# One z tile of each group projected inside the chunk steps, and the backward states decayed on GpSimd

**Trace summary.** The page is one execution under the profiler, slowest core; times in us unless marked ns, Lnnn a source line. Parts: engine busy times, 40 slices in busy tenths (PEclk is TensorE's granted clock), DMA queues, the critical chain, the costliest instruction groups (busy, mean ns, idle before and its releaser), DMA issues.

```text
span 2032.6 us, 30535 instructions
## 1 busy us (share of the span) xinstructions
PE 1975.5 (97%) x10759; PEld 1570.2 (77%) x10759; DVE 1336.3 (66%) x2721; ACT 1062.1 (52%) x2578; POOL 1245.8 (61%) x823
## 2 busy tenths in 40 slices
PE   8999999999999999999998989899999999999998
PEld 4888877888887788877886868677777777777887
DVE  7547566475574765756646776797697597587553
ACT  5455455555455554544554255783674674585320
POOL 0556865867758677686673535574475476386572
PEclk8999999999999999999999999999999999999999
DMA  9111232222223222122225424464365365367531
GB/s 304 43 58 59 75 99 60 78 64 70 83 62 92 68 76 84 55 84 84 65 89 178 164 83 105 137 185 139 116 178 158 97 174 171 104 196 230 179 124 42
DMA packets 117591, 229.27 MB, mean 113 GB/s; under 512 B 22464, under 2 KB 55872, under 8 KB 117440
## 3 DMA queue, kind: packets, MB, share of 16 engines
q1 hardware_dynamic: 117440, 227.32, 36.9%
HBM read 199.42 MB, written 27.86 MB: 112 GB/s over the span
## 4 chain that ended last, share of the span: by engine, by line
PE 74%; POOL 9%; issue 5%; DVE 4%; ACT 4%; SPq 2%; DMA 2%; POOLq 0%; DVEq 0%; ACTq 0%
PE pp L683 26%; PE po L683 10%; PE pp_s L2438 10%; PE sp_ L746 4%; PE tp L756 4%; PE po L830 2%; POOL vv L2337 2%; POOL trunk L2347 2%; POOL w_lo_s L2048 2%; PE yo_p L2642 2%; PE pp_s L2642 2%; PE po L819 2%; PE st_p L2642 1%; PE fill L2642 1%; DMA w_raw_s<-in_b_w 1%
## 5 line engine op out<-in xcount | busy, mean ns | idle before, releaser
L683 PE MATMUL pp<-h_forms_hi,w_f 128*128 128x512 f32 x1576 | 516.1, 396 | 2.4 <-POOL w_f L572 2.4
L683 PEld LDWEIGHTS pp<-h_forms_hi,w_f 128*128 128x128 f32 x1576 | 296.2, 188 | 76.3 <-issue 8.1
L683 PE MATMUL pp<-h_forms_lo,w_f 128*128 128x512 f32 x788 | 307.5, 390 | 0.0
L572 POOL TENSOR_TENSOR w_f<-w_raw,w_f 128x512 fp32r<-128x512 f32 x154 | 199.0, 1310 | 154.4 <-ACT w_f L1026 154.4
L2438 PE MATMUL pp_s<-h_hi,w_hi_s 128*128 128x512 f32 x624 | 270.0, 433 | 9.8 <-DVE stage_s L3101 7.0
L1087 ACT ACTIVATE prob<-prob,mz 128x256 f32<-128x256 f32 (+2 forms) x384 | 169.9, 444 | 161.1 <-DVE mz L1334 161.0
L2438 PE MATMUL pp_s<-h_hi,w_lo_s 128*128 128x512 f32 x624 | 245.1, 393 | 0.0
L2438 PE MATMUL pp_s<-h_lo,w_hi_s 128*128 128x512 f32 x624 | 244.7, 392 | 0.0
L572 POOL TENSOR_TENSOR w_f<-w_f_raw,w_f 128x512 fp32r<-128x512 f32 x117 | 150.9, 1290 | 95.4 <-ACT w_f L1026 95.1
L683 PE MATMUL po<-h_forms_hi,w_f 128*128 128x512 f32 x632 | 209.3, 391 | 0.0
L683 PEld LDWEIGHTS pp<-h_forms_lo,w_f 128*128 128x128 f32 x788 | 148.3, 188 | 28.5
(11 more groups left out here) (564 smaller groups left out, 4417.6 us busy)
## 6 DMA issues: line engine op xcount, KB each, us to landing
w_raw<-in_a_w SPq DMA_DIRECT2D x80, 512.0 KB, 3.6
rw<-cum_rows SPq DMA_DIRECT2D x32, 1024.0 KB, 6.1
w_raw_s<-in_b_w SPq DMA_DIRECT2D x40, 512.0 KB, 4.5
ew<-exp_rows SPq DMA_DIRECT2D x64, 256.0 KB, 7.3
v<-in_ada_w SPq DMA_DIRECT2D x48, 256.0 KB, 3.0
qk<-merge_rows SPq DMA_DIRECT2D x42, 256.0 KB, 4.3
yT_b<-trunk SPq DMA_DIRECT2D x32, 256.0 KB, 2.3
stage_s<-yT_b SPq DMA_DIRECT2D x14, 512.0 KB, 4.7
```

The source lines that it names most:

```text
L572: return nc.gpsimd.tensor_tensor(out, x, hi.bitcast(F32), ALU.subtract)
L683: last = nc.tensor.matmul(bank, w[:, b], h[:, b], start=b == 0 and t == 0, stop=b == KS - 1 and t == 2)
```

**Old kernel.**

| | before |
|---|---|
| median of 3 runs | 2038.86 us |
| lowest, highest | 2035.43, 2040.41 us |
| profiled execution | 2034.4 us, its span 2032.6 us |
| TensorE matmul (PE) | 1975.5 us busy, 97% of the span |
| VectorE (DVE) | 1336.3 us, 66% |
| ScalarE (ACT) | 1062.1 us, 52% |
| GpSimd (POOL) | 1245.8 us, 61% |
| mean granted TensorE clock | 0.995 of full |
| chain that ended last | PE 74%, POOL 9%, issue 5%, DVE 4%, ACT 4% |

**Task.**

```python
def _ssd_mixer(h, w_in, conv_w, conv_b, dt_bias, a_log, d_skip, norm_w, w_out):
    proj = h @ w_in                       # z (2048 columns) | x, B, C (3072) | dt (64)
    z, xbc, dt_raw = split(proj)
    xbc = silu(conv5(xbc) + conv_b)       # depthwise, 5 taps along the sequence
    xs, bm, cm = split(xbc)               # 32 heads of 64; 4 groups of state size 128
    dt_f, dt_b = softplus(dt_raw + bias)  # per direction
    y_f = _ssd_scan(xs, dt_f, a[0], bm, cm)            # forward
    y_b = flip(_ssd_scan(flip(xs), flip(dt_b), ...))   # backward
    y = (y_f + y_b + d_skip * xs) * silu(z)            # the z gate
    return _rms_norm(y, norm_w) @ w_out

# in _ssd_scan, over 8 chunks of 128 rows:
def step(hstate, inp):
    dec, st = inp
    return hstate * dec[..., None, None] + st, hstate
```

**Modification.** The first z tile of a group (two units of eight) is projected in the chunk steps of its own group, between the second and the third tile of x. Its two units have silu's product made at step 3 and are kept in the first two chunks of `x`, which are no longer read by then; at the start of the tail one multiplication each gates y. A step now has seven quarters and the tail's rounds three each. The convolution of unit 10 moves from step 7 to the head of the tail, and the loads and splits of weight tiles are placed anew. In the tails, GpSimd multiplies the backward state by its decay for all 8 heads at once (`decay_back`), and VectorE only adds what TensorE made.

```diff
     for g in range(GROUPS):
+        z = [(4 * g + i) * P for i in range(4)]
         if g < GROUPS - 1:
-            order += xbc(g + 1)
-        order += [(4 * g + i) * P for i in range(4)]
+            following = xbc(g + 1)
+            order += following[:2] + z[:1] + following[2:] + z[1:]
+        else:
+            order += z
...
-        QPS = 6
-
-
-        UNIT_A = {2: 2, 4: 5, 6: 8}
-        UNIT_B = {0: 0, 1: 1, 2: 3, 3: 4, 4: 6, 5: 7, 6: 9, 7: 10}
+        QPS = 7
+        Z_EARLY = 2
+        UNIT_A = {2: 2, 4: 4, 5: 6, 7: 9}
+        UNIT_B = {0: 0, 1: 1, 2: 3, 4: 5, 5: 7, 6: 8}
         SILU = {2: 0, 3: 1, 5: 2, 6: 3, 7: 4}
-        SPLIT_EARLY = {0: 1, 4: 4}
-        SPLIT_MID = {1: 2, 2: 3, 5: 5, 6: 6}
-        SPLIT_TAIL = {0: 7, 2: 8, 4: 9, 6: 10}
+        SPLIT_EARLY = {0: 1, 5: 5, 6: 6, 7: 7}
+        SPLIT_MID = {1: 2, 2: 3, 3: 4}
+        SPLIT_TAIL = {0: 8, 3: 9, 6: 10}
+        Z_TAIL = {1: 2, 2: 3, 3: 4, 5: 5, 6: 6, 7: 7}
         SPLIT_LAST = {0: 1, 2: 2, 4: 3}
+        def place_of_unit(u):
+            return u if u < 4 else u + 2
+        def place_of_z(i):
+            return 4 + i if i < Z_EARLY else 12 + i
+        def z_kept(i):
+            return x[:, i, :]
...
+                def decay_back(n, k):
+                    wait(pool, "h_ready", NU * n + k)
+                    if k >= 2:
+                        pool.wait_ge(hb_out[k % 2], (32 if k % 2 else 48) * n + 16 * (k // 2))
+                    nc.gpsimd.tensor_tensor(per_head(hb[:, k % 2, :]), per_head(hb[:, (k - 1) % 2, :]),
+                                            bcast(f_tot[:, 7 - k, 1, :], HD), ALU.mult).then_inc(S["hd_ready"], 1)
...
+                        if i >= 2:
+                            decay_back(j + 1, i - 1)
...
-                                wait(pe, "z_done", u - 1)
+                                wait(pe, "z_done", Z_EARLY * LAST + (u - 1))
+                            elif u < 6:
+                                wait(pe, "pp_free", free + (u - 1))
+                            elif u < 8:
+                                wait(pe, "z_done", Z_EARLY * j + (u - 5))
+                            elif u < 16:
+                                wait(pe, "pp_free", free + (u - 3))
                             else:
-                                wait(pe, "pp_free", free + (u - 1))
+                                wait(pe, "y_gated", 8 * j + (u - 13))
                         ins = project(u % 2, 10 * j + (XB + u // 2), u // 2 % 2, u % 2, q % 4)
                         if last and q == 28:
@@ -2611,21 +2644,15 @@
                         quarter(QPS * c + 2)
                         quarter(QPS * c + 3)
                         outputs(j, c)
-                        quarter(QPS * c + 4)
-                        quarter(QPS * c + 5)
+                        for q in range(4, QPS):
+                            quarter(QPS * c + q)
                     if last:
                         return
                     for i in range(8):
-                        f = i // 2 + XB
-                        if i < 2:
-                            wait(pe, "pp_free", free + (11 + i))
-                        else:
-                            wait(pe, "y_gated", 8 * j + (i - 1))
-                        for part in range(2):
-                            project(i % 2, 10 * j + (XB + f), f % 2, i % 2, part)
+                        quarter(QPS * CH + 3 * i)
+                        quarter(QPS * CH + 3 * i + 1)
                         unstage(j + 1, i)
-                        for part in range(2, 4):
-                            project(i % 2, 10 * j + (XB + f), f % 2, i % 2, part)
+                        quarter(QPS * CH + 3 * i + 2)
                         if i:
...
+                    def tangent_z(i):
+                        wait(act, "pp_full", units + (place_of_z(i) + 1))
+                        nc.scalar.activation(th[:, i % 2, :], pp[:, i % 2, :], ACT.Tanh,
+                                             scale=0.5).then_inc(S["z_tanh"], 1)
...
+                        if c == 3:
+                            tangent_z(0)
...
+                    middle(10)
                     for i in range(8):
                         if i == 0:
                             middle(11)
@@ -2924,13 +2962,14 @@
                             split(SPLIT_TAIL[i])
                         unstaged(j + 1, i)
                         if i == 0:
+                            wait(act, "z_done", Z_EARLY * (j + 1))
                             tanh(tile(5), 5)
+                        if i == 1:
                             wait(act, "silu_done", UB * j + 2 * UB)
-                        wait(act, "pp_full", units + UB + (i + 1))
-                        if i >= 2:
-                            wait(act, "y_gated", 8 * j + (i - 1))
-                        nc.scalar.activation(th[:, i % 2, :], pp[:, i % 2, :], ACT.Tanh,
-                                             scale=0.5).then_inc(S["z_tanh"], 1)
+                        if i in Z_TAIL:
+                            if Z_TAIL[i] >= 4:
+                                wait(act, "y_gated", 8 * j + (Z_TAIL[i] - 1))
+                            tangent_z(Z_TAIL[i])
...
-                        wait(dve, "hd_ready", 6 * n + (k - 7))
+                        wait(dve, "hd_ready", 12 * n + (k - 7))
+                        nc.vector.tensor_tensor(dst, dst, came, ALU.add).then_inc(S["h_ready"], 1)
+                        return
+                    if n:
+                        wait(dve, "hd_ready", 12 * n - 6 + k)
                         nc.vector.tensor_tensor(dst, dst, came, ALU.add).then_inc(S["h_ready"], 1)
                         return
...
+                    def keep_z(i):
+                        wait(dve, "z_tanh", 8 * j + (i + 1))
+                        nc.vector.scalar_tensor_tensor(z_kept(i), th[:, i % 2, :], 1.0, pp[:, i % 2, :],
                                                        ALU.add, ALU.mult).then_inc(S["z_done"], 1)
...
+                        if not last and c == 3:
+                            keep_z(0)
...
+                        if not last and c == 3:
+                            keep_z(1)
+                        if not last and c > 1 and c in UNIT_B:
                             u = UNIT_B[c]
                             convolve(ch, UB * j + (UB + u), u // 2, u % 2)
...
-                    convolve(ch, UB * j + (2 * UB - 1), 5, 1)
-                    silu(tile(5), 5)
-                    wait(dve, "y_added", NU * j + NU)
-                    for i in range(8):
-                        if i:
-                            update(j + 1, i - 1)
+                    def gate(i):
                         yv = y[:, i // 2, i % 2 * HALF:(i % 2 + 1) * HALF]
+                        if i < Z_EARLY:
+                            nc.vector.scalar_tensor_tensor(yv, z_kept(i), 0.5, yv, ALU.mult,
+                                                           ALU.mult).then_inc(S["y_gated"], 1)
+                            return
                         wait(dve, "z_tanh", 8 * j + (i + 1))
                         ch.link(nc.vector.scalar_tensor_tensor(yv, th[:, i % 2, :], 1.0, yv, ALU.add, ALU.mult))
                         nc.vector.scalar_tensor_tensor(yv, pp[:, i % 2, :], 0.5, yv, ALU.mult,
                                                        ALU.mult).then_inc(S["y_gated"], 1)
-                        if i in (3, 5):
-                            mask_products(j + 1, i // 4)
-                        if i == 5:
-                            lesser(j + 1, 0)
+                    for half in range(2):
+                        convolve(ch, UB * j + (2 * UB - 2 + half), 5, half)
+                    silu(tile(5), 5)
+                    wait(dve, "y_added", NU * j + NU)
+                    wait(dve, "z_done", Z_EARLY * (j + 1))
+                    gate(0)
+                    gate(1)
+                    gate(2)
+                    update(j + 1, 0)
+                    gate(3)
+                    update(j + 1, 1)
+                    gate(4)
+                    update(j + 1, 2)
+                    mask_products(j + 1, 0)
+                    update(j + 1, 3)
+                    gate(5)
+                    update(j + 1, 4)
+                    mask_products(j + 1, 1)
+                    lesser(j + 1, 0)
+                    gate(6)
+                    update(j + 1, 5)
+                    update(j + 1, 6)
+                    gate(7)
                     both(j + 1, 0)
```

More of the change, by code:

```diff
@@ L2228, in group @@
                 def group(j, last):
-                    loads = {0: 2, 2: 3} if last else {0: 2, 1: 3, 3: 4, 4: 5, 5: 6, 6: 7}
+                    loads = {0: 2, 2: 3} if last else {0: 2, 1: 3, 2: 4, 3: 5, 5: 6, 6: 7, 7: 8}
                     sp.wait_ge(hb_out[0], 48 * j + 48)
@@ L2257, in group @@
                     for i in range(8):
-                        if i % 2 == 0:
-                            load_w(sp, 10 * j + (XB + 8 + i // 2))
```

(26 more changed lines are left out.)

**Forecast.** TensorE was taken to bound the tail and, after the move, the steps: tail 56.7 to 47 us, steps 99.7 to 103.5, a group 156.4 to 150.5. Three groups give 17.7 us less: about 2021 us, between 2008 and 2036.

**After the run.** Change in run time: +0.43%.

The changed kernel takes 2048.11 us (median of 4 runs, 2045.92 to 2049.38) against 2038.97 for the kernel before (median of 4, 2035.43 to 2040.41): a ratio of 1.0043, interval 1.0027 to 1.0059. It is slower by 9 us, where 18 us less had been forecast.

The account below looks back on a forecast made before the run.

Parts of the forecast that it names:

- TensorE bounds the tail, so work taken out of it is saved there: Tail: TensorE busy all 56.70 us; moving out 11.0 leaves 45.7, plus 1.3 waiting for the moved convolution, taken as 47.
- Twelve microseconds of TensorE are lost in each group's steps and can be filled: Steps: TensorE's work is about 87 of 99.7 us, so some 12 us a group can take the moved 11.0.
- Waits and handoffs take 5.5 us of the steps after the move: Steps: TensorE's work becomes about 98 us; with handoffs still imperfect the steps take 103.5.
- VectorE's sum of busy time: Steps: VectorE loses one convolution (4 passes of 0.75), gains two passes, and falls from 90.37 to about 89 us.
- The rival that the prediction named: TensorE's fixed-order waits make steps grow the full 11 us, tail gives back only 9: 2045 us; chance of slower 0.05.
- The decay on GpSimd is worth almost nothing: Tail: the GpSimd decay alone gains almost nothing, as VectorE is idle for half of the tail.

**Why the prediction was wrong.**

**The main cause.** The change made the kernel slower because TensorE, whose order is fixed, came to the first quarter of three units before VectorE had convolved the unit that held the bank: 2.04, 3.59 and 0.69 us in the second group (1.3 in place of 2.04 in the first), 18.2 us in 9 waits of the three groups where the kernel before had 7.0 in 8. The longest of them is followed by about 6 us at half clock, which costs 2.6 us more (the same 48 matmuls took 11.20 us with it, and 8.60 in a group of the kernel with the z tile alone, where it did not come). Shown by taking most of it back: with the outputs of the scan put ahead of the waiting quarter in steps 2 and 7, and nothing else touched, the changed kernel took 2037.15 us in place of 2048.11, and the steps of its second group 108.6 us in place of 114.9. In its three groups the waits are 6.5 us shorter (11.7 in place of 18.2) and the clock falls once and not three times, which at 2.6 us each is 5.2: together near the 11 us between the medians, and above the 8.3 between the two profiled executions. How much each of the two steps gave was not taken apart. Against the kernel before, the same two terms come to more (11.2 and 7.8 us) than the three groups grew by (479.96 us after, 467.34 before): the kernel before lost more in other ways, 2.6 us of it in waits of the scan's products for the weights and the assembly, the rest not traced.

**TensorE bounds the tail, so work taken out of it is saved there: right.** The forecast was a tail of 47 us with 1.3 us of waiting at its head; measured were 45.7, with 0.7 of waiting ahead of it.

**Twelve microseconds of TensorE are lost in each group's steps and can be filled: wrong, and the step that failed first.** The prediction added up TensorE's instructions in the steps to 87 us of 99.7 and took the rest as spare. For the products of the scan's output with the states the sum took 0.89 us, the time of 8 matmuls, seven times. Six of the eight steps have these products in both directions, 16 matmuls and 1.78 us, and two have 8; only this count gives the 542 matmuls that the steps hold (288 of the projection, 14 that make states, 128 and 112 of the two products). With 6 times 1.78 and 2 times 0.89 in place of 7 times 0.89, TensorE's work in the steps was about 93 us and not 87, and after the move 104 and not 98. With the convolutions cut to 64 columns, so that TensorE hardly waits, a group took 151.0 us in the kernel before and 150.4 to 151.0 in the changed one: that is 5.4 us under 156.4 and not 12, and moving the tile adds next to nothing to it. The busy time of the page, 95.93 us for TensorE in steps of 99.7, was nearer to the truth than the sum that set it aside. The Trainium skill, "Perfetto Trace Analysis" (Tensor Engine Instruction), says that TensorE's end times are a model and not observed, which is a reason to count instructions, but a count has to hold every instruction of the stretch.

**Waits and handoffs take 5.5 us of the steps after the move (103.5 forecast, less 98): wrong.** Measured are about 10.8 (114.9 less 93.1 and 11.0 of moved work), where the kernel before had 6.6 (99.7 less 93.1). So of the 11.4 us by which the steps were forecast too short, 6 are the count and 5 the waits with the lower clock. With seven quarters in place of six, the quarter that needs unit 2's bank came to stand ahead of the outputs in step 2, and the convolution of unit 9, which step 7's fourth quarter needs, went from ahead of the last chunk's weights to behind them. The prediction looked at VectorE's sum of busy time and not at where each convolution stands when TensorE asks for its bank. The sum was off too: forecast about 89 us, measured 96.16 after 90.37. The convolution that was to leave the steps is still made in that window, since the tail's first quarter waits for it, and the 64 instructions that make the chunks' weights took 24.9 us in place of 21.2.

**The rival that the prediction named**, slower at 2045 us, was right in kind: TensorE's losses are waits in a fixed order, and the steps grow by at least the 11 us moved in. That 2045 lies near the measured 2048 is in part luck, as its terms were others: the steps grew by 15.2 us and not 11, and the tail gave back all 11.0 and not 9; no chain of state, add and decay bound the tail.

**The decay on GpSimd is worth almost nothing: too low.** With it alone the kernel took 2034.53 us against 2039.70, ratio 0.9982 (0.9967 to 0.9997). The tails did not move (56.70 us both times), as the prediction's reason says; the steps behind them got 2 us shorter, which it left out. A minimum on VectorE that took 3.43 us beside a GpSimd split took 1.21 once VectorE came to it sooner. With the z tile moved and the decay left on VectorE the ratio was 1.0060.

**What to carry to other kernels.**

Before filling an engine's idle time, count its work in the stretch from all of its instructions, or cut what it waits for and measure what is left: here 151 us a group, and the hoped-for 12 us were 5. When the number of pieces per step changes, go through the first piece of every unit and ask which buffer it waits for and what stands behind it in the engine's order; independent work belongs ahead of a piece that may wait. A wait of TensorE can cost more than its own length: behind one of 3.6 us here, the lower clock cost another 2.6.

**What the runs showed of the hardware.**

The clock falls after some waits and not after others of the same length: after 3.59 us it was 0.50 for about 6 us in all three groups of the changed kernel, and after 3.56 us in the second group of the kernel with the z tile moved and the decay left on VectorE it stayed at 1.00, a difference of 2.6 us in the same 48 matmuls. Shorter waits were followed by a fall too: with TensorE's order changed and two silus made a step earlier, the clock read 0.54 in the 2 us behind a wait of 2.56 us and 0.59 behind one of 2.42, but 1.00 behind two of 2.55.

VectorE and GpSimd hold each other up. A first case are the 3.43 against 1.21 us of one VectorE minimum beside a GpSimd split that took 2.38 against 3.51. A second are eight equal instructions of the weights (`vv`, 128x128, two inputs from SBUF), in the kernel before:

```profile
L3026 DVE SCALAR_TENSOR_TENSOR vv<-cbm,fac,vv x8: 340/342/1517, 1473.0 to 1477.1; 128x128 f32<-128x128 f32 x8
L3026 DVE SCALAR_TENSOR_TENSOR vv<-cbm,fac,vv x1: 1371/1371/1371, 1474.5 to 1474.5; 128x128 f32<-128x128 f32 x1
```

The first takes 1.52 us, the second 1.37 (its own row below) and six about 0.34. The first two end at 1474.54 and 1475.9, just behind GpSimd's split of a weight tile (to 1474.4) and its addition (to 1475.7). The Trainium skill, "SBUF — State Buffer" (section "SBUF: two separate sides"), calls the port pair that the two engines share an exclusive lock, held for a whole instruction; by that, an instruction blocked until the one on the other engine ends is what one would see, and the trace agrees. In the changed kernel one of the eight weights ahead of the long wait (1552.0 to 1555.3) takes 1.39 us. So this adds to how late a convolution comes, though no run here took it away alone.
